# Scaled GLA tiles through three buffers, the first expert's weights ahead of the last embedding, z rows split around the expert rows

**Profiler page.** How to read it: one execution, slowest core, us unless ns; L and a number is a source line. 1 busy time by engine, 2 the same in 40 slices (tenths; PEclk the granted TensorE clock), 3 DMA queues, 4 the chain that set the end, 5 groups by cost and what they waited for, 6 DMA issues and landing times.

```text
span 1806.7 us, 28010 instructions
## 1 busy us (share of the span) xinstructions
PE 1754.2 (97%) x8526; PEld 1421.5 (79%) x8526; DVE 1046.3 (58%) x1284; ACT 861.3 (48%) x1115; POOL 244.1 (14%) x346
## 2 busy tenths in 40 slices
PE   7999999999999999989999999999999999999985
PEld 6888888888888777768888877678888888888862
DVE  3113545551101343664444866399999999999946
ACT  3132322331212555522231232188888888888843
POOL 0011122211010000020000004131111212111100
PEclk9999999999999999999999999999999999999998
DMA  7242323322133423684323622699999999999747
GB/s 261 98 123 100 118 86 125 125 84 87 72 115 134 146 94 104 217 317 166 117 94 114 245 86 74 219 408 421 385 391 387 386 393 387 392 383 388 300 162 292
DMA packets 116682, 388.33 MB, mean 215 GB/s; under 512 B 23825, under 2 KB 31249, under 8 KB 92050
## 3 DMA queue, kind: packets, MB, share of 16 engines
q1 hardware_dynamic: 90466, 315.26, 46.9%
q0 software_dynamic: 26160, 72.31, 10.9%
HBM read 335.21 MB, written 69.14 MB: 224 GB/s over the span
## 4 chain that ended last, share of the span: by engine, by line
PE 90%; DMA 4%; DVE 3%; issue 1%; ACT 1%; SPq 0%; POOL 0%; DVEq 0%; ACTq 0%; POOLq 0%
PE ps L897 48%; PE ps L1210 19%; PE ps L1233 9%; PE ps L1061 2%; PE ps L996 2%; PE ps L1150 2%; PE ps L1159 1%; PE ps L1023 1%; PE ps L1074 1%; PE ps L948 1%; DMA a_n<-arena 1%; DMA y_n<-arena 1%; PE ps L1220 1%; PE ps L1012 1%; DMA arena<-in_x 1%
## 5 line engine op out<-in xcount | busy, mean ns | idle before, releaser
L1298 ACT ACTIVATE act_h<-arena 128x1024 fp32r (+2 forms) x292 | 293.3, 1015 | 76.3 <-PE ps L1233 38.5
L2099 DVE TENSOR_TENSOR act_l<-arena,act_h 128x1024 fp32r<-128x1024 f32 x256 | 307.3, 1222 | 15.3 <-ACT act_h L1298 7.7
L897 PE MATMUL ps<-act_h,wgt_h 128*128 128x512 f32 x752 | 296.4, 394 | 8.4 <-DVE wgt_l L1676 6.8
L1298 ACT ACTIVATE arena<-ps 128x512 f32<-128x512 f32 (+5 forms) x245 | 143.4, 604 | 331.2 <-PE ps L897 263.2
L897 PE MATMUL ps<-act_l,wgt_h 128*128 128x512 f32 x752 | 293.3, 390 | 0.0
L897 PE MATMUL ps<-act_h,wgt_l 128*128 128x512 f32 x752 | 293.3, 390 | 0.0
L1298 ACT ACTIVATE wgt_h<-arena 128x1024 fp32r (+2 forms) x216 | 221.8, 1050 | 89.7 <-PE ps L897 40.1
L1676 DVE TENSOR_TENSOR wgt_l<-arena,wgt_h 128x1024 fp32r<-128x1024 f32 (+1 forms) x88 | 102.0, 1187 | 268.4 <-ACT wgt_h L1298 264.2
L897 PE MATMUL ps<-wgt_h,act_h 128*128 128x512 f32 (+1 forms) x640 | 248.8, 389 | 1.3 <-DVE wgt_l L1676 0.8
L897 PE MATMUL ps<-wgt_h,act_l 128*128 128x512 f32 (+1 forms) x640 | 243.3, 380 | 0.0
L897 PE MATMUL ps<-wgt_l,act_h 128*128 128x512 f32 (+1 forms) x640 | 243.2, 380 | 0.0
(11 more groups left out here) (191 smaller groups left out, 2502.6 us busy)
## 6 DMA issues: line engine op xcount, KB each, us to landing
arena<-in_expert_w_gate SPq DMA_DIRECT2D x64, 1024.0 KB
arena<-in_expert_w_up SPq DMA_DIRECT2D x64, 1024.0 KB
arena<-in_expert_w_down SPq DMA_DIRECT2D x64, 1024.0 KB
arena<-in_w_in SPq DMA_DIRECT2D x12, 2048.0 KB, 9.7
z_t<-arena POOLq DMA_DIRECT2D x56, 256.0 KB, 2.3
arena<-z_t SPq DMA_DIRECT2D x40, 256.0 KB, 3.2
arena<-y_n SPq DMA_DIRECT2D x16, 512.0 KB, 7.5
kv_n<-arena POOLq DMA_DIRECT2D x24, 256.0 KB, 2.3
```

What stands on the lines that cost most here:

```text
L897: ins = pe.matmul(out, left(x, k), right(y, k), start=k == 0 and (x, y) == (0, 0), stop=k == KC - 1 and x == 1)
L1298: return act.activation(out, in_, f, **kw)
L2099: dve.tensor_tensor(dst[:, w * c:w * (c + 1), :], arrived(src, m, b, slice(w * c, w * (c + 1))), f(high[:, w * c:w * (c + 1), :]), ALU.sub ...
```

**Timings so far.**

| | before |
|---|---|
| median of 3 runs | 1812.53 us (1810.54 to 1815.49) |
| profiled execution, its own time | 1808.81 us |
| its span in the profile | 1806.7 us |
| TensorE busy | 1754.2 us, 97% |
| VectorE busy | 1046.3 us, 58% |
| ScalarE busy | 861.3 us, 48% |
| mean granted clock of TensorE | 0.991 |
| chain that ended last | PE 90%, DMA 4%, DVE 3%, issue 1%, ACT 1% |

**Computes.**

```python
z    = x @ w_in                     # GLA q,k,v,gate,r | SWA q,k,v | gate_a | gate_b
a    = GLA(...)                     # o * rsqrt(mean(o^2) + eps) * norm_g * silu(r), 4 heads
b    = SWA(...)
mix  = (sig(gate_a) * (a @ W_a) + sig(gate_b) * (b @ W_b)) @ w_out
x1   = LN1(alpha * x + mix)
ple  = (p @ W_ple) * sig(x1 @ W_pg + b_pg)
y    = HMoE(x1)                     # top-1 group, top-2 experts, SwiGLU, exact dispatch
out  = LN2(alpha * x1 + y + ple)
```

**Change tried.** Three separate parts.

1. `finish_a`: tiles take their rows from one of three pairs of buffers (`FIN`), where before there were two. The rows of tile 0 are asked for among the last stores of the scan's output gate, those of tiles 1 and 2 right behind; the norm's weights (`ng_bc`) are asked for ahead of four branch loads and without a wait for the last store of `o_d`. Tiles 0 to 3 are scaled one step earlier than before.
2. First expert: three of the four chunks of its gate weights are split by ScalarE and VectorE ahead of the last embedding tile's own work, and for the first block `hidden` now comes ahead of `x_low`.
3. End: z tiles 0 to 3 and 6 are loaded ahead of the expert rows, tile 7 behind the rows of tile 6, tiles 4 and 5 behind the first twelve loads of rows.

```diff
         ssq = take(NT, GH)
-        fin_o = [mT[:, KC // 2 + t, :] for t in range(2)]
-        fin_r = [mT[:, KC // 2 + 2 + t, :] for t in range(2)]
+        fin_even = mT[:, KC // 2 + 2, :], mT[:, KC // 2 + 3, :]
+        fin_odd = mT[:, KC // 2, :], mT[:, KC // 2 + 1, :]
+        FIN = (fin_even, nat, fin_odd, fin_even, fin_odd, fin_even, fin_odd, fin_even)
+        FIN_AT = ((0, 32), (0, 64), (1, 32), (0, 96), (1, 64), (0, 128), (1, 96), (0, 160))
+        FIN_NEXT = {0: 3, 2: 4, 3: 5, 4: 6, 5: 7}
         ng_bc = arena[:, AREA + 4 * D:AREA + 5 * D]
...
                 sp.wait_ge(a_st[t % 2], 16 * (t // 2 + 1))
+                if t == 0:
+                    sp.wait_ge(a_st[1], 16)
                 if t > 1:
...
                 gla_store(t)
+            sp.dma_start(ng_bc, bcast(a["gla_norm_g"], D)).then_inc(gu_ld, 16)
             for q in range(12, 2 * KC):
                 load_b(q)
-            sp.wait_ge(go_st, 16 * (NT + 1))
-            sp.dma_start(ng_bc, bcast(a["gla_norm_g"], D)).then_inc(gu_ld, 16)
...
             def load_z(t):
-                sp.dma_start(zt[t], z2_d[t * P:(t + 1) * P, :]).then_inc(z_held[t] if t < HELD else z_ld, 16)
-            for t in range(NT):
+                done = z_held[t] if t < HELD else z_ld if t < SUMMED else n_loaded[t - SUMMED]
+                sp.dma_start(zt[t], z2_d[t * P:(t + 1) * P, :]).then_inc(done, 16)
+            for t in (*range(HELD), SUMMED):
                 load_z(t)
-                if t == HELD:
-                    sp.dma_start(l2g, bcast(a["ln2_g"], D)).then_inc(l2_ld, 16)
-                    sp.dma_start(l2b, bcast(a["ln2_b"], D)).then_inc(l2_ld, 16)
+            sp.dma_start(l2g, bcast(a["ln2_g"], D)).then_inc(l2_ld, 16)
+            sp.dma_start(l2b, bcast(a["ln2_b"], D)).then_inc(l2_ld, 16)
             sp.wait_ge(y_st, n_blocks * 16 + 16)
...
                     load_y(t, ya[t - SUMMED], f_a[t - SUMMED])
+                if t == SUMMED:
+                    load_z(NT - 1)
+            for t in range(HELD, SUMMED):
+                load_z(t)
             for n, t in enumerate(ORDER):
...
+            def fin_load_r(t):
+                if t < 3:
+                    pool.wait_ge(ev_stored[t % 2], 16 * (E_END + NT // 2 + t // 2 + 1))
+                pool.dma_start(FIN[t][1], r_d[t * P:(t + 1) * P, :]).then_inc(o_ld[FIN_AT[t][0]], 16)
+
+            def fin_load_o(t):
+                pool.dma_start(FIN[t][0], o_d[t * P:(t + 1) * P, :]).then_inc(o_ld[FIN_AT[t][0]], 16)
+
             for i in range(NS):
...
                     store(t % 2, B_R + i * (NT // 2) + t // 2, r_d[t * P:(t + 1) * P, i * SL:(i + 1) * SL], ev[t % 2])
+                    if (i, t) == (NS - 1, NT - 3):
+                        fin_load_r(0)
+                        pool.wait_ge(go_st, 32)
+                        fin_load_o(0)
+            pool.wait_ge(o_ld[0], FIN_AT[0][1])
+            pool.wait_ge(gu_mm, 2 * NT)
+            fin_load_r(1)
+            pool.wait_ge(go_st, 48)
+            fin_load_o(1)
+            pool.wait_ge(go_st, 16 * (NT + 1))
+            fin_load_r(2)
+            fin_load_o(2)
             for b in range(2):
                 pool.wait_ge(ev_stored[b], 16 * (E_END + NT))
-            for t in range(2):
-                pool.dma_start(fin_r[t], r_d[t * P:(t + 1) * P, :]).then_inc(o_ld[t], 16)
-            pool.wait_ge(go_st, 16 * (NT + 1))
-            for t in range(2):
-                pool.dma_start(fin_o[t], o_d[t * P:(t + 1) * P, :]).then_inc(o_ld[t], 16)
             for t in range(NT):
...
                 pool.wait_ge(a_ok[j], t // 2 + 1)
-                if t + 2 < NT:
-                    pool.dma_start(fin_r[j], r_d[(t + 2) * P:(t + 3) * P, :]).then_inc(o_ld[j], 16)
-                    pool.dma_start(fin_o[j], o_d[(t + 2) * P:(t + 3) * P, :]).then_inc(o_ld[j], 16)
+                if t == 0:
+                    pool.wait_ge(o_ld[0], FIN_AT[1][1])
+                if t in FIN_NEXT:
+                    fin_load_r(FIN_NEXT[t])
+                    fin_load_o(FIN_NEXT[t])
                 pool.dma_start(a_d[t * P:(t + 1) * P, :], a_out[j]).then_inc(a_st[j], 16)
...
+            def first_gate(chunks):
+
+                for c in chunks:
+                    act.wait_ge(m_ld[0][c // 2], 16)
+                    if c < WC - 1:
+                        act.wait_ge(w_used, (S_END - 1) * (WC - 1) + c + 1)
+                    else:
+                        act.wait_ge(pj_done[1], B_PG + NT)
+                    func(wgt_h[:, 2 * c:2 * c + 2, :], arrived(ring_up, 0, 0, slice(2 * c, 2 * c + 2))
+                         ).then_inc(m_hi[0], 1)
+
             for i in range(NS):
...
                     n = i * (NT // 2) + t // 2
+                    if (i, t) == (NS - 1, NT - 1):
+                        first_gate(range(WC - 1))
                     act.wait_ge(pj_free[t % 2], B_PG + n + 2)
...
-            for c in range(WC):
-                if c % 2 == 0:
-                    act.wait_ge(m_ld[0][c // 2], 16)
-                if c < WC - 1:
-                    act.wait_ge(w_used, (S_END - 1) * (WC - 1) + c + 1)
-                else:
-                    act.wait_ge(pj_done[1], B_PG + NT)
-                func(wgt_h[:, 2 * c:2 * c + 2, :], arrived(ring_up, 0, 0, slice(2 * c, 2 * c + 2))).then_inc(m_hi[0], 1)
+            first_gate(range(WC - 1, WC))
             split_expert(1, 0, u_h, ring_up, um_done, False)
...
                 j = t % 2
-                dve.wait_ge(o_ld[j], 32 * (t // 2 + 1))
+                dve.wait_ge(o_ld[FIN_AT[t][0]], FIN_AT[t][1])
                 if t == 0:
                     dve.wait_ge(gu_ld, 48)
-                    dve.wait_ge(tp_lo, TL_B)
+                if t < 2:
+                    dve.wait_ge(tp_lo, TL_B - 2 + 2 * t)
                 if t > 1:
...
                     cut = slice(h * GV, (h + 1) * GV)
-                    dve.scalar_tensor_tensor(a_out[j][:, cut], fin_o[j][:, cut], ssq[:, t, h:h + 1], fin_r[j][:, cut],
+                    dve.scalar_tensor_tensor(a_out[j][:, cut], FIN[t][0][:, cut], ssq[:, t, h:h + 1], FIN[t][1][:, cut],
                                              ALU.mult, ALU.mult).then_inc(dve_own, 1)
...
                         b_low(q)
-                if i == 0 and 4 * h + c:
-                    finish_a(4 * h + c - 1)
-                if (i, h, c) == (1, 0, 0):
-                    finish_a(NT - 1)
+                done = i * 2 * CPS + h * CPS + c
+                if done < CPS:
+                    finish_a(done)
+                elif CPS < done <= NT:
+                    finish_a(done - 1)
                 if i == 1 and 4 * h + c > 2:
...
                 dve.scalar_tensor_tensor(z2p[j], x1p[j], ALPHA, ptmp[j], ALU.mult, ALU.add).then_inc(z2_ok[j], 1)
+            def low_expert(m, b, dst, high, src, chunks=range(WC)):
+                w = dst.shape[1] // WC
+                for c in chunks:
+                    dve.wait_ge(m_hi[m], b * WC + (c + 1))
+                    dve.sem_inc(t_dve, 1)
+                    dve.tensor_tensor(dst[:, w * c:w * (c + 1), :], arrived(src, m, b, slice(w * c, w * (c + 1))),
+                                    f(high[:, w * c:w * (c + 1), :]), ALU.subtract).then_inc(m_lo[m], 1)
+
             dve.wait_ge(pw_ld, 64)
...
                     j, n = t % 2, i * (NT // 2) + t // 2
+                    if (i, t) == (NS - 1, NT - 1):
+                        low_expert(0, 0, wgt_l, wgt_h, ring_up, range(WC - 1))
                     dve.wait_ge(pj_done[j], B_PG + n + 1)
...
-            def low_expert(m, b, dst, high, src, chunks=range(WC)):
-                w = dst.shape[1] // WC
-                for c in chunks:
-                    dve.wait_ge(m_hi[m], b * WC + (c + 1))
-                    dve.sem_inc(t_dve, 1)
-                    dve.tensor_tensor(dst[:, w * c:w * (c + 1), :], arrived(src, m, b, slice(w * c, w * (c + 1))),
-                                    f(high[:, w * c:w * (c + 1), :]), ALU.subtract).then_inc(m_lo[m], 1)
-
             def hidden(b, first):
...
                 if first:
+                    hidden(b, True)
                     x_low(b + 1)
-                    hidden(b, True)
                     low_expert(1, b + 1, u_l, u_h, ring_up)
...
                 hid_low(b)
-            low_expert(0, 0, wgt_l, wgt_h, ring_up)
+            low_expert(0, 0, wgt_l, wgt_h, ring_up, range(WC - 1, WC))
             low_expert(1, 0, u_l, u_h, ring_up)
...
                 dve.wait_ge(f_a[t - SUMMED], F_A + 32)
-                if t == SUMMED:
-                    dve.wait_ge(z_ld, 16 * HELD)
+                dve.wait_ge(n_loaded[t - SUMMED], Z_LAST + 16)
                 for c in range(2):
...
                 dve.wait_ge(f_pe, t + 1)
+                if t == HELD:
+                    dve.wait_ge(z_ld, 16 * (SUMMED - HELD))
                 dve.scalar_tensor_tensor(zt[t], bank(2 * (t % HELD), 2), 1.0, zt[t], ALU.mult, ALU.add,
...
```

(1 more changed line is left out.)

**After the run.** The edit hardly moved the run time (-0.29%).

| | before | after |
|---|---|---|
| median of 17 runs | 1812.53 us (1808.94 to 1816.04) | 1807.44 us (1803.11 to 1812.17) |
| profiled execution, its own time | 1808.81 us | 1810.39 us |
| its span in the profile | 1806.7 us | 1808.8 us |
| TensorE busy | 1754.2 us | 1760.6 us |
| mean granted clock of TensorE | 0.991 | 0.989 |

The ratio of after to before is 0.9971 (95% interval 0.9962 to 0.9981): the change takes 3.4 to 6.9 us of 1812.5 away, at the middle 5.3 us. That is just under 0.3%; the forecast was 14 us.

The account below looks back on a forecast made before the run. The prediction took the kernel as bound by TensorE, busy for 97% of the span. Its terms, 8 (scan) + 4 (first expert) + 2 (end) = 14 us, led from 1812.5 to 1798.5 us; it predicted 1798 us, range 1792 to 1806.

Parts of the forecast that it names:

- First expert: At the first expert's start: the 3.3 us weight wait goes, the 3.4 us hidden-row wait shortens, 1 us lost; together 4 us.
- the end: Last scatter of expert rows to kernel end: 4 us less with three fewer transfers ahead, about 2 back, net 2 us.
- The other half of that step: Last scatter of expert rows, 8.35 us before: expected 4 us less with three fewer transfers ahead of it.
- Scaled GLA tiles: Scan's scaled tiles: earlier rows and a third buffer win back the 6.8 us TensorE wait and 1.55 us of clock, 7 to 8.3 us.
- The rival that fell: Posed after the measurement, no chance given: end neutral, gain given back at second w_out slice, waiting 2.7 us against 0.8.

**Why the prediction was right or wrong.**

The prediction was 1798 us; 1807.44 us were measured, a gain of 5.3 us instead of 14. The direction was right, and the parts in the scan and at the first expert gave most of what was forecast for them. The step that failed is the end: it was forecast at 2 us of gain, from a last scatter 4 us shorter and about 2 us given back, and beside the other two parts it cost 5.6 us, with about 3 us of uncertainty either way.

**The end, the main cause.** The change moves three z tiles of 512 KB from ahead of the expert rows to behind the last scatter. With all eight z tiles put back ahead of the expert rows and everything else kept, the kernel took 1801.3 us, 10.9 us below before; with the new end, 1807.44. With the new order kept but these three loads left out, it took 1800.1 us. So the loss comes from the three loads, 1.5 MB, behind the scatter and not from the order of the others. The reason stands in the table of stretches: columns are the stretch, its length, then busy us of PE, PEld, DVE, ACT and POOL, the granted clock, the share of the DMA engines and GB/s. First the kernel after, from 5 us behind the landing of the last scatter (at 1759.0 us):

```profile
1764.00:1769.00 5.00, 5.00 (x6) 2.10 (x7) 1.48 (x2) 0.00 (x0) 0.00 (x0) 0.52 1.01 408
1769.00:1774.00 5.00, 1.30 (x4) 0.45 (x3) 3.79 (x6) 3.67 (x8) 0.00 (x0) 0.82 1.03 420
1774.00:1779.00 5.00, 5.00 (x6) 1.93 (x7) 4.93 (x6) 2.40 (x7) 0.00 (x0) 0.50 1.03 419
1779.00:1784.00 5.00, 5.00 (x13) 2.31 (x12) 2.77 (x5) 3.27 (x7) 0.00 (x0) 0.99 1.02 392
```

and the same four stretches with the late loads left out, where the scatter landed at 1755.7 us:

```profile
1760.70:1765.70 5.00, 5.00 (x6) 2.16 (x7) 2.43 (x2) 0.00 (x0) 0.00 (x0) 0.52 1.02 413
1765.70:1770.70 5.00, 3.57 (x9) 1.44 (x8) 4.82 (x8) 4.56 (x12) 0.00 (x0) 1.00 1.03 420
1770.70:1775.70 5.00, 5.00 (x13) 2.19 (x12) 4.91 (x7) 4.54 (x10) 0.00 (x0) 1.00 1.07 360
1775.70:1780.70 5.00, 5.00 (x13) 2.13 (x12) 2.62 (x4) 4.32 (x10) 0.00 (x0) 1.00 0.97 367
```

The DMA engines are full from some 5 us behind the landing on: in after for 20 us at 392 to 420 GB/s, where without the late loads the rate falls to 360 GB/s after 10 us. At these 392 to 420 GB/s the 1.57 million bytes take 3.7 to 4.0 us. Ahead of the scatter the same bytes ran beside the end of the last expert block and its two scatters; behind it they stand in line with the expert rows, which VectorE and TensorE wait for, and with the stores of the output, which free the two buffers that VectorE writes. That is seen in the transfers (engine, count, size, median us from issue to landing), first in the kernel after, then in the kernel before, both over the end:

```profile
arena<-y_n SPq DMA_DIRECT2D x16, 512.0 KB, 8.3
...
out<-arena SPq DMA_DIRECT2D x8, 512.0 KB, 4.3
```

```profile
arena<-y_n SPq DMA_DIRECT2D x16, 512.0 KB, 7.5
...
out<-arena SPq DMA_DIRECT2D x8, 512.0 KB, 3.0
```

It is this traffic that costs, and not a wait for the late tiles themselves: z tile 7 landed 7.9 us after its issue at 1760.8 us, ahead of its own expert rows, for which VectorE waited until 1771.2 us; tiles 4 and 5 landed at most 14.6 us after their issue at 1766 us, and VectorE took up the first of them at 1790.8 us without a wait. Such a delay is passed on by the order of SyncE's queue: the load of tile 5's expert rows stands behind the store of an earlier output tile, so a late store makes late rows, and in the kernel after VectorE then stood 2.8 us for TensorE's sum, which itself ran in part at the lower clock (the last eight products took 5.29 us at a granted clock of 0.69, in before 3.70 us at 1.00). This last piece does not belong to the late loads alone: in the trace with the old end put back the same products took 5.40 us at 0.70. The loads stand on the same queue as the stores. The Trainium skill (DMA: Bandwidth & Descriptors, "Issuing engines are not separate DMA queues") says that transfers from the scalar, sync and GpSimd queues end on the same 16 DMA engines and interleave. By that rule another queue would not have parted them; no run here tried one.

The other half of that step missed too: the last scatter became shorter, but by little. From the issue of the scatter before it to its landing, the three kernels with three tiles fewer ahead took 16.0, 15.4 and 16.1 us, the three with the old end 17.7, 17.2 and 16.4: 1.3 us at the mean, not 4. The chain of two scatters, with ScalarE's copies between them, keeps its length for the most part, with ten loads beside it or with seven.

**Scaled GLA tiles: forecast 7 to 8.3 us, measured 5.3 us alone.** The mechanism was right: VectorE lowered the second branch slice's weights behind scaled tiles that waited for their rows, and TensorE stood 6.8 us. With this part alone the kernel took 1807.16 us against 1812.93 (ratio 0.9971, a gain of 3.3 to 7.4 us), and its trace has 0.6 us left of that wait. The forecast left out that VectorE, still in order, is late elsewhere: TensorE now waits 1.3 to 2.5 us (in five of the six traces that have this part, 1.3 to 2.0) for a bank that VectorE empties between two scaled tiles. In the kernel after this wait of 1.3 us and the 0.5 us left of the other make up 1.8 of the 2.4 us between the 8.3 us forecast and the 5.9 us by which the trace got shorter up to the product of the first GLA slice.

**First expert: forecast 4 us, measured 3.1 us in the traces.** From the first product of the embedding's gate to the first of the fifth expert block (1046.80 and 1246.37 us in before), three traces without this part took 199.6, 200.5 and 200.7 us, and five with it 197.1 to 197.3. The wait of 3.3 us for the weights is gone; that for the hidden rows went from 3.4 to 1.7 us, and the second block's rows, now split later than the hidden rows, are waited for 2.6 us where it was 0.8. That exchange was forecast at 1 us of loss and cost 1.8. No run had this part alone. By the timed runs it is worth 5.6 us (0.9971 for the scan alone less 0.9940 for both), with an uncertainty of about 3 us; the traces are the closer measure.

**The rival that fell.** In the profiled execution after, TensorE also waited 2.7 us for the second slice of `w_out`, where it had waited 0.8, and looked as if it gave the scan's gain back. That alone cannot explain the result: putting the old end back changes only what comes behind that slice, and it brought the kernel to 1801.3 us; and the scan's own 5.3 us stand with a wait of 2.1 us there. That wait was 0.8 and 1.0 us in the two traces without the scan's change and 0.9, 1.2, 2.0, 2.1, 2.5 and 2.7 us in the six with it. Whether the change makes it longer stays open, and so does how often the long wait occurs in the timed runs, as one execution of each kernel was traced: those of the two fastest kernels had the short wait, 1.2 us with the old end and 0.9 us without the late loads.

**Also open: the size of the end's loss.** Beside the other two parts the new end cost 5.6 us, alone 1.3 (ratio 1.0007, 0.9994 to 1.0019). The intervals hardly meet, at 2.5 to 3.4 us; with the first expert at the 3.1 us of its traces, an estimate puts the loss at 3.1 us (5.3 us of the scan and 3.1 less the 5.3 of all three parts). The one kernel that leaves the late loads out shows the cause, not why it weighs less in the kernel before. With the new end alone the median from issue to landing was 8.3 us for the expert rows, as in after, but 3.1 us for the output's stores and not 4.3. The end also differs from trace to trace: with 1.5 MB late, 49.8 and 45.3 us from the landing to the end, with none 41.8 to 44.9.

**What to carry to other kernels.**

Before a load is moved to later, ask whether the DMA engines are free there: for 20 of the last 50 us they ran at 392 to 420 GB/s here, and 1.5 MB moved into that stretch cost more than it took off the stretch ahead. Ahead of the last scatter the same three loads cost nothing that the runs can tell: the kernel took 1801.3 us with them there and 1800.1 us without them. Price each part of a change with its own run; here two good parts hid a bad one behind a net gain, and putting that one part back doubled it, from 5.3 to 10.9 us.

**What the runs showed of the hardware.**

A short wait of TensorE can cost 60 to 80% of its length again in clock. Behind the wait for the `w_out` slice, the next 48 products took 11.13 to 11.17 us in the four traces where it had waited 0.8 to 1.2 us, and 12.72 to 12.80 us in the four where it had waited 2.0 to 2.7 us. The granted clock shows it; first the kernel before, then after; columns are the stretch, its length, busy us of PE, PEld, DVE, ACT and POOL, the granted clock, the share of the DMA engines and GB/s:

```profile
990.00:995.00 5.00, 4.15 (x19) 3.16 (x18) 4.58 (x5) 4.95 (x7) 0.00 (x0) 1.00 0.00 0
```

```profile
990.00:995.00 5.00, 5.00 (x17) 3.91 (x16) 4.59 (x6) 3.60 (x4) 0.00 (x0) 0.66 0.08 19
```

At 1.00 the array has its upper level, 2.4 GHz; a mean of 0.66 over these 5 us is a mixture of that and 1.2 GHz. So in after this one wait took 2.7 us and 1.7 us more, by a slice of weights that landed 9.43 us after its issue instead of 7.60.
